# Matmuls on constants in TensorE's long pauses, in a two-layer transformer kernel on one core

**Trace summary.** The page is one execution under the profiler, slowest core; times in us unless marked ns, Lnnn a source line. Parts: engine busy times, 40 slices in busy tenths (PEclk is TensorE's granted clock), DMA queues, the critical chain, the costliest instruction groups (busy, mean ns, idle before and its releaser), DMA issues. The chain is left out here.

```text
span 2596.1 us, 25234 instructions
## 1 busy us (share of the span) xinstructions
PE 2329.8 (90%) x7572; PEld 1272.4 (49%) x7572; DVE 1720.3 (66%) x4232; ACT 1155.1 (44%) x3145; POOL 878.3 (34%) x802
## 2 busy tenths in 40 slices
PE   7999799999998999899989998799989888888787
PEld 3776445543563434454545544478755443333222
DVE  3845898876667657657667776554547666666665
ACT  2351458853545444444444444411424444444444
POOL 0000344443444334444344444100114433444442
PEclk9999899999999999999999999999989999999999
DMA  8423899999999999999999999596059999999997
GB/s 337 158 90 102 343 426 426 408 427 426 405 426 427 425 427 411 427 426 426 425 425 420 425 426 416 238 355 211 23 215 386 427 427 426 427 426 427 427 427 315
DMA packets 146681, 949.70 MB, mean 366 GB/s; under 512 B 16496, under 2 KB 22128, under 8 KB 44272
## 3 DMA queue, kind: packets, MB, share of 16 engines
q0 software_dynamic: 112608, 834.72, 76.8%
q1 hardware_dynamic: 33936, 113.37, 11.7%
HBM read 946.98 MB, written 1.05 MB: 365 GB/s over the span
## 5 line engine op out<-in xcount | busy, mean ns | idle before, releaser
L1080 PE MATMUL pY<-uv,diag 128*128 128x512 f32 x3072 | 1457.1, 612 | 194.8 <-ACT diag L1142 187.5
L1297 DVE SCALAR_TENSOR_TENSOR uv<-uv,H 128x1024 f32<-128x1024 f32 x768 | 940.1, 1225 | 565.4 <-DMA uv<-uv_dram,idx 556.5
L987 POOL DMA_INDIRECT uv<-uv_dram,idx x768 | 856.4, 1115 | 1298.3 <-PE pY L1080 1107.4
L1080 PEld LDWEIGHTS pY<-uv,diag 128*128 128x128 f32 x3072 | 559.1, 192 | 962.5 <-issue 533.6
L1134 ACT ACTIVATE gelu<-dots 128x1 f32<-128x1 f32 x768 | 154.9, 202 | 898.9 <-DVE uv L1297 894.5
L1142 ACT ACTIVATE diag<-cst,coef 128x128 f32<-128x128 f32 x768 | 308.3, 401 | 72.1 <-ACT coef L1138 1.5
L1138 ACT ACTIVATE coef<-gelu,gate 128x1 f32<-128x1 f32 x768 | 226.3, 295 | 28.1 <-ACT gelu L1134 0.4
L1010 PE MATMUL pqs<-hT,wring 128*128 128x256 f32 x544 | 126.0, 386 | 3.9 <-PEq L71 3.9
L1010 PEld LDWEIGHTS pqs<-hT,wring 128*128 128x128 f32 x544 | 105.7, 195 | 32.2 <-issue 18.9
L127 PE MATMUL plh<-hT,wring 128*128 128x256 f32 x512 | 114.2, 384 | 3.0 <-PEq L71 3.0
L127 PEld LDWEIGHTS plh<-hT,wring 128*128 128x128 f32 x512 | 97.8, 192 | 17.3 <-issue 3.8
(11 more groups left out here) (424 smaller groups left out, 2090.3 us busy)
## 6 DMA issues: line engine op xcount, KB each, us to landing
wring<-peer_q_dram SPq DMA_DIRECT2D x36, 512.0 KB
arena<-ada_w_dram POOLq DMA_DIRECT2D x8, 2048.0 KB, 9.8
wring<-w_in_dram SPq DMA_DIRECT2D x24, 512.0 KB
aw<-ada_w_dram POOLq DMA_DIRECT2D x6, 2048.0 KB, 10.3
uv<-uv_dram,idx POOLq DMA_INDIRECT x768
arena<-ada_w_dram SPq DMA_DIRECT2D x12, 1024.0 KB, 8.9
arena<-hg_zz_dram SPq DMA_DIRECT2D x16, 512.0 KB
wring<-hg_zz_dram SPq DMA_DIRECT2D x16, 512.0 KB
```

The lines of the kernel that those rows point to most:

```text
L987: nc.gpsimd.indirect_dma_start(out=uv[:, n % SLOTS, :], out_offset=None, in_=t[f"uv{l}"], in_offset=bass.IndirectOffsetOnAxis(ap=idx[:, s ...
L1080: last = nc.tensor.matmul(pY[:, b, half * 512:(half + 1) * 512], diag[:, n % DIAGS, :], uv[:, n % SLOTS, D + half * 512:D + (half + 1) * 512],
L1297: v.scalar_tensor_tensor(out=uv[:, j, 0:D], in0=uv[:, j, 0:D], scalar=1.0, in1=H2[:, own, :], op0=ALU.mult, op1=ALU.mult, accum_out=dots[: ...
```

**Starting point.**

| | before |
|---|---|
| time, median of 3 | 2599.58 us (2599.14 to 2600.57) |
| time of the profiled execution | 2597.88 us |
| its span | 2596.1 us |
| mean granted clock of TensorE | 0.976 |
| busy share PE, DVE, ACT, POOL | 90%, 66%, 44%, 34% |
| DMA, mean over the span | 366 GB/s |

**Reference program.**

```python
for l in range(DEPTH):
    need_ctx = l < DEPTH - 1
    mod = jnp.split((sc @ ada_w[l] + ada_b[l])[:, None, :], N_MOD, axis=-1)
    h = modulate(rms_norm(x, norm1_g[l]), mod[0], mod[1])
    hc = modulate(rms_norm(xc, norm1_g[l]), modc[0], modc[1])
    if l % 2 == 0: y, yc = mla_conv_mixer(h, hc, need_ctx, ...)
    else:          y, yc = hgrn_mixer(h, hc, l, need_ctx, ...)
    x = x + mod[2] * y
    h2 = modulate(rms_norm(x, norm2_g[l]), mod[3], mod[4])
    x = x + mod[5] * peer_ffn(h2, peer_w_q[l], peer_sub_keys[l], peer_u[l], peer_v[l])
    if need_ctx:
        ...   # the same for xc
return rms_norm(x, final_norm_g)

def peer_ffn(h, w_q, sub_keys, u, v):
    ...
    s = jnp.einsum('nhpd,hpkd->nhpk', q, sub_keys)
    sv, si = lax.top_k(s, PEER_TOPK)      # then the best 16 of the 256 pairs: eidx, gate
    ...
    act = jax.nn.gelu(jnp.einsum('nd,nhkd->nhk', xb, u[eb]), approximate=False)
    return jnp.einsum('nhk,nhkd->nd', gb * act, v[eb])
```

**Patch.**

`keep_warm` issues `count` matmuls of 128x512 with the first 512 columns of the constants as data, into a PSUM bank that holds nothing at that time; nothing reads the result. It is called at nine places: ahead of the first modulation (9), the sums over x (3) and the first transposed probabilities (3) in the front, and at its end (4); ahead of the first pick of a PEER phase (9 in layer 0, 3 in layer 1); at layer 0's end ahead of the last turn (3) and behind it (3); ahead of the second turn in layer 1's opening (7).

```diff
--- before.py
+++ after.py
@@ -213,7 +213,7 @@
                 finish = RowFinish(nc, sem, 0, picks, xT, modT, gainT, vecs, ident,
                                    {"x": H2[:, 0:2, :], "gate": gate, "next": hT[:, :, T:N2]}, row, (turned, banks[0][:]),
                                    s_pick, context, None)
-                context.finish = finish
+                context.finish, finish.data = finish, cst
                 return mixer, context, finish
 
             with phase_semaphores() as layer_sem:
@@ -231,7 +231,7 @@
                            sums=row_sums, spread=None)
             finish = RowFinish(nc, sem, 1, picks, xT, modT, gainT, vecs, ident, {"gate": gate, "gain": gain}, row,
                                [x[:] for x in banks], s_pick, None, (V_FIN, out, s_out))
-            finish.spare = banks
+            finish.spare, finish.data = banks, cst
             return (finish,)
 
         def output(sem, sides, pY, pqs, pt, uv, diag, small, H2, qT, S, keys, s_keys, s_sc, s_sce):
@@ -239,7 +239,7 @@
             row = row_norm(sem, "rno", src=lambda b: four(pY[:, b, :]), gate=hT[:, 4:8, 0:T], temp=lambda b: hT[:, 0:4, 0:T],
                            residual=lambda b: xT[:, 4 * b:4 * b + 4, 0:T], junk=lambda b: four(H2[:, b, :]),
                            sums=row_sums, spread=lambda b: diag[:, b, :])
-            return RowOutput(nc, t, sem, xT, modT, gainT, vecs, ones, ident, hT[:, :, 0:T], by_feature, xT[:, :, T:N2], V_HGN,
+            return RowOutput(nc, t, sem, cst, modT, gainT, vecs, ones, ident, hT[:, :, 0:T], by_feature, xT[:, :, T:N2], V_HGN,
                              pY, pqs, pt, banks, uv, small, hT[:, :, T:N2], H2, qT, S, keys, s_keys, s_sc, s_sce, first, w_loaded,
                              wring, acc_ready, acc_free, load_tile, row)
 
@@ -430,6 +430,8 @@
                 tile(0, 2 * p, whole)
                 tile(0, 2 * p + 1, whole)
 
+            pe.wait_ge(s_zero, 3)
+            keep_warm(nc, po[:], gatedc[:].rearrange("p k n -> p (k n)"), 9)
             pe.wait_ge(s_sc, 1)
             pe.wait_ge(s_cond, 16)
             modulate(0, A[0], whole)
@@ -441,6 +443,7 @@
             modulate(2, B[0], whole)
             turn_rows(1)
             pe.wait_ge(n_rs, 1)
+            keep_warm(nc, po[:], cst, 3)
             sums(0, B[1][:, XX])
             turn_part(0)
             turn_rows(2)
@@ -498,6 +501,8 @@
                 fill(0)
                 if 1 <= u <= len(UNITS):
                     v = u - 1
+                    if v == 0:
+                        keep_warm(nc, po[:], cst, 3)
                     pe.wait_ge(at["exp"], v + 1)
                     if v >= 2:
                         pe.wait_ge(at["copied"], v - 1)
@@ -552,6 +557,7 @@
             modulate(4, A[1], range(4, KT))
             turn_part(4)
             turn_rows(4)
+            keep_warm(nc, po[:], cst, 4)
 
         @block.scalar
         def _(act):
@@ -1050,6 +1056,7 @@
                     queries(h, 1)
                     scores(h)
             pe.wait_ge(rows_copied, 2 * BLOCKS)
+            keep_warm(nc, pY[:, 1, 0:512], cst, 9 if l == 0 else 3)
             for n in range(picks):
                 s, k = divmod(n, TOPK)
                 h, b = place(s)
@@ -1087,6 +1094,8 @@
             for n in TAIL:
                 for side in sides:
                     side.tensor(pe, n)
+            if l == 0:
+                keep_warm(nc, pY[:, 0, 0:512], cst, 3)
 
         @block.scalar
         def _(act):
@@ -1388,6 +1397,12 @@
             eng.tensor_scalar(to, own, gain, shift, ALU.mult, ALU.add).then_inc(self.h_dve, 1)
 
 
+def keep_warm(nc, bank, data, count):
+
+    for _ in range(count):
+        nc.tensor.matmul(bank, data[:, 0:P], data[:, 0:512], start=True, stop=True)
+
+
 def feature_rows(nc, bank, half, column, ident):
 
     for k in range(4):
@@ -1446,6 +1461,7 @@
                     else:
                         pe.wait_ge(row.h_act, 4)
                         pe.wait_ge(row.h_dve, 4)
+                        keep_warm(nc, self.banks[0], self.data, 3)
                     row.turn(pe, b, self.banks)
         else:
             for x in range(4):
@@ -1526,11 +1542,11 @@
 
 class RowOutput:
 
-    def __init__(self, nc, t, sem, xT, modT, gainT, vecs, ones, ident, sq, O, gated, hg_gain, Y_bank, pq_bank, pt, banks, uv, small,
+    def __init__(self, nc, t, sem, data, modT, gainT, vecs, ones, ident, sq, O, gated, hg_gain, Y_bank, pq_bank, pt, banks, uv, small,
                  hT, H2, qT, S, keys, s_keys, s_sc, s_sce, first, w_loaded, wring, acc_ready, acc_free, load_tile, row):
 
         self.nc, self.t, self.modT, self.gainT, self.vecs, self.ones, self.ident = nc, t, modT, gainT, vecs, ones, ident
-        self.sq, self.O, self.gated, self.hg_gain = sq, O, gated, hg_gain
+        self.data, self.sq, self.O, self.gated, self.hg_gain = data, sq, O, gated, hg_gain
         self.pY, self.pqs, self.pt, self.b = Y_bank, pq_bank, pt, banks
         self.diag = uv[:, 0, :].rearrange("p (m n) -> p m n", n=P)
         self.on = uv[:, 1, :].rearrange("p (h n) -> p h n", n=T)
@@ -1657,6 +1673,7 @@
         scores(0)
         for k in range(4, KT):
             product(1, k)
+        keep_warm(nc, self.pt, self.data, 7)
         row.turn(pe, 1, (self.b[1], self.b[0]))
         queries(1, self.pt.rearrange("p (a n) -> p a n", n=P))
         rows(1)
```

**After the run.** The kernel needs nearly the same time, 0.35% less.

The changed kernel took 2590.75 us (median of 8 runs, 2586.65 to 2596.08), the kernel before 2600.07 us beside it (8 runs, 2598.41 to 2602.33): the ratio is 0.9965, 95% interval 0.9955 to 0.9975, so 9 us or 0.35% are gone.

The account below looks back on a forecast made before the run. The prediction took gathers filling the DMA engines to bound most of the span, with TensorE's speed counting only where stages begin or end. Its terms came to 8.7 us together, so 2591 us, 2587 to 2596 in 8 of 10 cases.

Parts of the forecast that it names:

- No pause was to end at the lower clock: All filled waits: three fillers last 2.6 us, four 3.5, seven 6.1, all shorter than their waits; pauses end at upper clock.
- the 1 us counted for them: Sums over x in the front: they give 1.8 us, of which 1 counts, since VectorE is full later in the front.
- The attention's first wait: In the front, eight projection records behind this wait take 3.62 us, 1.8 at the upper clock; gain 1.8 us.
- The end of the front: Four fillers ahead of layer 0 give 2.4 us but hold up the barrier by 0.7, so 1.7 us.
- The join to the recurrence phase: Granted clock of 0.83 over 10 us costs 1.7 us; new matmuls ahead of the barrier leave 1.2 us.
- Layer 1's opening, 3 of 4.2 us: Turn gives 1.8 us, queries 0.6, first two picks 1.8; of 4.2 us 3 count, as DMA starves behind them.
- The 0.6 us for the queries behind the turn: In layer 1's opening, the queries that follow the turn gain 0.6 us.
- The nine at the start and the nine of layer 0: These fillers lie ahead of waits on transfers and VectorE, and give nothing.
- The forecast way to a slower time: Fillers at the lower clock delay two barriers and layer 1's turn by some 3 us each: 2608 us; slower by over 0.2%: 0.06.

Follow-up runs that it names:

- the 23 at the four places: The changed kernel with only the fillers at the attention's first wait, front's end, layer 0's end and layer 1's opening: 2592.82 us, ratio 0.9973 to the kernel before.

**Why the prediction was right, and where its steps missed.**

The main cause: after pauses TensorE ran at the lower of its two clock levels, and matmuls on constants in those pauses kept it at the upper one, so that the products behind the pauses took less time. The kernel went from 2600.07 to 2590.75 us, ratio 0.9965 (0.9955 to 0.9975). The added instructions as such don't do it: with the same 44 matmuls at the same places, but two columns each instead of 512, so that the pauses stayed nearly empty, the kernel took 2599.03 us, ratio 0.9996 (0.9985 to 1.0008), the first pick of layer 1 again 3.78 us instead of 1.88, and the first queries of layer 0 9.31 us instead of 7.14. This agrees with the Trainium skill ("TensorE: Matmul & The Clock Gate", section "What's actually happening"), by which the hardware doesn't count instructions but looks at how busy the array has been.

The forecast was 2591 us from a sum of 8.7 us; seven stage differences over eight traces (the kernel before, the kernel after and six variants with fewer, shorter or more fillers) add up to 8.8 us. That the two meet so closely is in part luck: one term of the forecast was not there, one came out smaller and three larger, and measured to the next place or to the end of the span instead of just behind the fillers the same gains add up to 5.4 us. Term by term:

- **No pause was to end at the lower clock.** This step failed at two of the places that have work behind them. Ahead of the sums over x the three fillers started as soon as TensorE was free and ended 3.66 us before the data came; the sums took 5.41 us as before (5.38), and the 1 us counted for them was not there. Three had been sized for the pause of the trace before, 3.05 us; with the whole change TensorE was done 2.4 us earlier, since the first modulation took 7.03 us instead of 9.72, and the data came 1 us later, so that the pause was 6.5 us long. With seven fillers, which left 0.56 us, the sums took 3.72 us. Ahead of layer 0's first pick nine fillers left 2.80 us, and the first two picks took 5.34 us (6.53 before); with eleven 1.98 us each.
- **The attention's first wait, 1.8 us.** Right: 2.0 us on average, 1.89 us instead of 3.62 for the eight projection records.
- **The end of the front, 2.4 less 0.7 us for the barrier.** Right in kind: the queries gain 2.3 us, the barrier comes 0.9 us later. The four fillers ran at the upper clock, 3.68 us, but ended at 248.26 us, after ScalarE (247.34), for which the barrier had waited before.
- **The join to the recurrence phase, 1.2 us.** Right in the sign, with terms that I had not seen: the turn gains 1.2 us, the barrier is 1.2 us later, and the first projections gain 1.9, so 1.9 us just behind it. That this reaches the end isn't shown: further on TensorE waits for the weights of the values (2.2 to 6.8 us idle in the eight traces), and from the first projection to layer 1's first turn the traces with these fillers are 0.8 us shorter on average, with a scatter of 4 us.
- **Layer 1's opening, 3 of 4.2 us.** The turn gained what was forecast (3.78 to 2.05 us), and so did the first pick (3.75 to 1.88), which the forecast had taken for the first two. The 0.6 us for the queries behind the turn were not there: they took 5.05 us instead of 4.24, since they came to wait for the rows that ScalarE still had to scale (1.35 us for the first eight records, then 0.53 us idle). In their place the 16 query records behind the first pick gained 1 us (4.57 to 3.62). From the turn to the ninth pick it is 3.5 us. From the first pick on it is 2.85, of which 2.6 us is seen at the end of the span: 642.6 to 643.8 us in the four traces with these fillers, 644.6 to 646.6 in the four without. Here the gathers wait for the picks, so TensorE's time counts; from 10 to 20 us behind the first pick's start the DMA moved 428 GB/s instead of 329.
- **The nine at the start and the nine of layer 0 give nothing.** Right for layer 0: even with both picks at the upper clock it took 21.73 us from the first to the ninth, against 21.48 before. The DMA is full meanwhile (426 GB/s from 280 to 290 us), and VectorE's dot products wait for the gathers. For the start it follows from the sums, which began at 47.48 us against 46.45 although the first modulation took 7.03 us instead of 9.72: they wait for a transfer. Without these 18 and the three of the sums the kernel took 2592.82 us, ratio 0.9973 (0.9963 to 0.9983).
- **The forecast way to a slower time**, fillers at the lower clock that hold up two barriers and a turn by 3 us each, didn't happen: three took 2.74 us and four 3.68 us, and the two barriers came 0.9 and 1.2 us later.

What stays open: that each place alone gives its part of the total. With only the fillers of layer 1's opening the ratio was 0.9996, with only those at layer 0's end 0.9990, with only those of the front and of layer 0's start 0.9996, each with an interval of about 0.0011 to either side; they add up to 0.18%, half of the whole change's 0.35%, with intervals that meet. Layer 0's picks took 1386.6 to 1391.1 us over the eight traces, a scatter as large as the gain of a place, and on average 1.9 us more in the four traces that begin them earlier; whether this stream takes back part of the front's gain isn't settled. From the first queries to the last pick of layer 0, 0.4 us of the queries' 2.3 is left on average.

**What to carry to other kernels.**

A pause on TensorE can cost twice: the pause, and the work behind it at half the clock. Fillers pay where that work is on the path and where they run until shortly before the wait ends: ahead of the same sums, those that stopped 3.66 us before the data bought nothing (5.41 us against 5.38), those that ran to 0.56 us before it bought 1.7 us. A pause must be sized with the other fillers in place, as work sped up ahead of it makes it longer (3.05 us before, 6.5 with the change). And a gain seen just behind the fillers is not yet one of the kernel: follow it to the next wait for a transfer. Ahead of a barrier they must end before the engine that ends it now, or part of the gain goes back (0.9 of 2.3 us here).

**What was not expected of the hardware.**

With fillers that left 1.24, 1.30, 1.32, 1.59, 1.83 or 2.18 us idle, the work behind ran at the upper clock; with 2.80 and 3.66 us left, at the lower, for all or part of it. But the length of the pause alone doesn't decide it:

- In the front, a pause of 1.28 us behind 24 records of one and two columns was followed by 16 projection records in 3.53 us in the traces of the kernels before and after, and in 5.86 to 6.12 us in those of the six variants. The granted clock from 54 to 62 us was 1.00 in those two and 0.57 to 0.64 in the six.
- In the kernel after, a pause of 2.21 us ahead of the product of the values, with no filler near, was followed by a granted clock of 0.66 over 5 us.
- In layer 0's picks, near 843 us, all eight traces have a pause of 3.05 us. In six the clock fell behind it (granted clock over 8 us 0.79 in the kernel before), in two it did not (1.00, once with fillers only in layer 1's opening, once with the 23 at the four places).

So fillers made the upper clock likelier where they shortened a pause; no length was found that is safe.

The end of the recurrence phase and the start of layer 1's opening trade with each other, with no filler near. From the product of the values to the opening, and from there to its first turn, the eight traces (before, after and six variants) show either 135.4 to 135.7 and 31.0 us, or 134.3 to 134.4 and 32.6 us, four of each. The windows at the start of the opening, of the kernel before and then of the kernel after, show the lower clock in both, for longer in the second:

```profile
1880.00:1890.00 10.00, 8.88 (x52) 7.57 (x52) 3.63 (x8) 2.41 (x3) 0.00 (x0) 0.83 0.65 237
```

```profile
1870.00:1880.00 10.00, 9.01 (x54) 8.74 (x54) 1.72 (x4) 2.40 (x5) 0.00 (x0) 0.71 0.66 238
```

What decides between the two pairs of values was not tried.
